# A hybrid decoder layer on 8 cores: one bias table with a mask added by TensorE, norm weights broadcast by GpSimd, and the last down piece in two halves

## The edit

Three things are changed. The bias table holds one column for each distance modulo 128 (128 x 8 x 128), VectorE reads it twice for the two key blocks, and a mask of 128 x 256 with 0 or -1e30 is added by TensorE as a product with the identity that opens each head's sum of scores. GpSimd makes the rounded copies of the mask and of the identity. The two post-norm weights arrive as four rows of 512 on partitions 0, 32, 64 and 96, and GpSimd broadcasts each to 128 partitions; the pair for the mixing part follows its multiply of the pooling weights, the pair for the end follows the first hidden tile. The last down piece is loaded, split and multiplied as two pieces of 512 columns.

```diff
--- before.py
+++ after.py
@@ -56,7 +56,9 @@
...
         PIECES += [("down", FF_TILES * (_g - 1) + c, COLS) for c in range(FF_TILES)]
-PIECES += [("down", c, COLS) for c in range(FF_TILES * (GROUPS - 3), FF_TILES * GROUPS)]
+LAST_DOWN = FF_TILES * GROUPS - 1
+PIECES += [("down", c, COLS) for c in range(FF_TILES * (GROUPS - 3), LAST_DOWN)] + [("down_half", h, HALF) for h in range(2)]
 PIECE = {(what, i): n for n, (what, i, _) in enumerate(PIECES)}
...
@@ -107,11 +109,16 @@
...
         logits = sb("logits", [P, HEADS, 2 * TOK])
-        bias = sb("bias", [P, HEADS, 2 * TOK])
+        bias = sb("bias", [P, HEADS, TOK])
+        mask_raw = sb("mask_raw", [P, 2 * TOK])
+        mask = sb("mask", [P, 2 * TOK], F32R)
+        ident_r = sb("ident_r", [P, P], F32R)
+        rows = sb("rows", [P, HALF])
         g_mix = x_raw[:, :, HALO, :]
-        g_last = bias[:, 4:8, :].rearrange("p h k -> p (h k)")
+        g_last = bias[:, :, :].rearrange("p h k -> p (h k)")
...
@@ -210,6 +219,8 @@
...
             what, i, _ = PIECES[n]
+            if what == "down_half":
+                return w_down[LAST_DOWN][:, HALF * i:HALF * i + HALF]
             return {"kv": w_kv, "u": w_u, "q": w_q, "out": w_out, "gate_up": w_gate_up, "down": w_down}[what][i]
...
@@ -245,6 +256,7 @@
...
                 load_piece(PIECE[("u", i)])
+            sp.dma_start(mask_raw[:, :], mask_rows).then_inc(mask_in, 16)
             sp.dma_start(bias[:, :, :], bias_rows).then_inc(bias_in, 16)
...
@@ -252,13 +264,7 @@
...
             sp.dma_start(scale_b[:, :], scale_rows).then_inc(scale_in, 16)
-            for n in range(PIECE[("out", 1)], PIECE[("out", 6)]):
-                load_piece(n)
-            sp.wait_ge(xt_full, 4)
-            sp.wait_ge(halo_squared, 2)
-            sp.dma_start(g_mix, g_rows[0].rearrange("p (h n) -> p h n", h=2)).then_inc(g_mix_in, 16)
-            for n in range(PIECE[("out", 6)], len(PIECES)):
+            for n in range(PIECE[("out", 1)], len(PIECES)):
                 load_piece(n)
...
@@ -269,10 +275,32 @@
...
             nc.gpsimd.memset(vv[:, :, :, :].bitcast(F32), 0.0).then_inc(zeros_ready, 1)
+            pool.wait_ge(small_in, 16)
+            nc.gpsimd.tensor_copy(ident_r[:, :], ident)
+            pool.wait_ge(mask_in, 16)
+            nc.gpsimd.tensor_copy(mask[:, :], mask_raw[:, :]).then_inc(mask_ready, 1)
             pool.wait_ge(wp_in, 16)
...
                                     ALU.mult).then_inc(wp_scaled, 1)
+            pool.wait_ge(rows_in, 16 * 4)
+            pool.wait_ge(xt_full, 4)
+            pool.wait_ge(halo_squared, 2)
+            pool.wait_ge(wp_scaled, 1)
+            for h in range(2):
+                if h == 1:
+                    pool.wait_ge(g_mix_ready, 1)
+                nc.gpsimd.partition_broadcast(g_mix[:, h, :], rows[32 * h:32 * h + 1, :]).then_inc(g_mix_ready, 1)
+            pool.wait_ge(logits_ready, HEADS)
+            pool.wait_ge(hid_ready, 1)
+            pool.wait_ge(g_mix_ready, 2)
+            for h in range(2):
+                if h == 1:
+                    pool.wait_ge(g_last_ready, 1)
+                nc.gpsimd.partition_broadcast(g_last[:, HALF * h:HALF * h + HALF],
+                                              rows[64 + 32 * h:64 + 32 * h + 1, :]).then_inc(g_last_ready, 1)
...
@@ -293,6 +321,8 @@
...
             act.dma_start(sm[:, :], small).then_inc(small_in, 16)
+            for i in range(4):
+                act.dma_start(rows[32 * i:32 * i + 1, :], g_rows[i:i + 1, :]).then_inc(rows_in, 16)
             act.wait_ge(cleared, 1)
...
@@ -451,8 +481,6 @@
...
                     high(FIRST_FFN + n)
-                if g == GROUPS - 6:
-                    act.dma_start(g_last, g_rows[1]).then_inc(g_last_in, 16)
                 hidden_hi(g)
...
@@ -560,8 +588,9 @@
...
                 nc.vector.tensor_tensor_reduce(
-                    out=logits[:, slot, :], in0=ps[:, BANK_SCORES[u][i // 2], 256 * (i % 2):256 * (i % 2) + 256],
-                    in1=bias[:, slot, :], scale=1.0, scalar=sm[:, SINKS + slot:SINKS + slot + 1], op0=ALU.add,
+                    out=logits[:, slot, :].rearrange("p (b k) -> p b k", b=2),
+                    in0=ps[:, BANK_SCORES[u][i // 2], 256 * (i % 2):256 * (i % 2) + 256].rearrange("p (b k) -> p b k", b=2),
+                    in1=bias[:, slot, :].unsqueeze(1).broadcast_to([P, 2, TOK]), scale=1.0, scalar=sm[:, SINKS + slot:SINKS + slot + 1], op0=ALU.add,
                     op1=ALU.max, accum_out=stat[:, u, 0, i:i + 1]).then_inc(logits_ready, 1)
...
@@ -635,7 +664,7 @@
...
-            dve.wait_ge(g_mix_in, 16)
+            dve.wait_ge(g_mix_ready, 2)
             dve.wait_ge(out_squared, 1)
...
@@ -704,7 +733,7 @@
...
-            dve.wait_ge(g_last_in, 16)
+            dve.wait_ge(g_last_ready, 2)
             dve.wait_ge(f_squared, 1)
...
@@ -797,10 +826,11 @@
...
                 for i in range(SLOTS_PER_UNIT):
+                    to = ps[:, BANK_SCORES[u][i // 2], 256 * (i % 2):256 * (i % 2) + 256]
+                    nc.tensor.matmul(to, ident_r[:, :], mask[:, :], start=True, stop=False)
                     for p in (HI, LO):
-                        last = nc.tensor.matmul(ps[:, BANK_SCORES[u][i // 2], 256 * (i % 2):256 * (i % 2) + 256],
-                                                q_t[:, SLOTS_PER_UNIT * u + i, :], kk[:, p, i % KV_HEADS, :],
-                                                start=p == HI, stop=p == LO)
+                        last = nc.tensor.matmul(to, q_t[:, SLOTS_PER_UNIT * u + i, :], kk[:, p, i % KV_HEADS, :],
+                                                start=False, stop=p == LO)
                 last.then_inc(scores_full, 1)
...
@@ -853,6 +883,7 @@
...
             last.then_inc(rs_tail_full, 1)
+            pe.wait_ge(mask_ready, 1)
             pe.wait_ge(kk_lo, 1)
...
@@ -936,7 +967,11 @@
...
                 return product(ps[:, BANK_DOWN[h], :], [hid_t[g % 3][:, p, P * c:P * c + P] for p in (HI, LO)], weights(n, h),
-                               (g, c) == (0, 0), (g, c) == (GROUPS - 1, FF_TILES - 1))
+                               (g, c) == (0, 0), False)
+            def last_product(h):
+                return product(ps[:, BANK_DOWN[h], :], [hid_t[(GROUPS - 1) % 3][:, p, P:2 * P] for p in (HI, LO)],
+                               weights(PIECE[("down_half", h)], 0), False, True)
...
@@ -967,12 +1002,13 @@
...
             pe.wait_ge(hid_lo, g + 1)
-            for c in range(FF_TILES):
-                await_lo(pe, PIECE[("down", FF_TILES * g + c)])
-                last = down_product(g, c, 0)
-            last.then_inc(down_full, 1)
-            for c in range(FF_TILES):
-                down_product(g, c, 1).then_inc(pieces_used, 1)
+            await_lo(pe, PIECE[("down", LAST_DOWN - 1)])
+            down_product(g, 0, 0)
+            await_lo(pe, PIECE[("down_half", 0)])
+            last_product(0).then_inc(down_full, 1)
+            down_product(g, 0, 1).then_inc(pieces_used, 1)
+            await_lo(pe, PIECE[("down_half", 1)])
+            last_product(1).then_inc(pieces_used, 2)
...
@@ -1004,12 +1040,18 @@
...
-def _bias_rows(rel_bias, core):
+def _bias_rows(rel_bias):
+    dist = (np.arange(TOK)[:, None] - np.arange(TOK)[None, :]) % TOK
+    return rel_bias[_buckets()[dist]][:, :, SLOT_HEADS].transpose(0, 2, 1)
+def _mask_rows(core):
...
     seen = (dist >= 0) & (dist < TOK) & ((core > 0) | (np.arange(2 * TOK) >= TOK)[None, :])
-    rows = rel_bias[_buckets()[np.clip(dist, 0, TOK - 1)]][:, :, SLOT_HEADS].transpose(0, 2, 1)
-    return np.where(seen[:, None, :], rows, np.float32(MASKED))
+    return np.where(seen, np.float32(0.0), np.float32(MASKED))
...
@@ -1034,7 +1076,8 @@
...
         "scale_rows": flat(np.broadcast_to(arr(pool_scale)[0], (P, POOL_WIDTH))),
-        "g_rows": flat(np.stack([np.broadcast_to(arr(g)[0], (P, D)) for g in (g_post_mix, g_post_ffn)])),
+        "g_rows": flat(np.concatenate([arr(g)[0] for g in (g_post_mix, g_post_ffn)]).reshape(4, HALF)),
+        "bias_rows": flat(_bias_rows(arr(rel_bias))),
         "w_kv": flat(w_in.reshape(2, 4, P, -1).transpose(0, 2, 1, 3)[..., 1024:1280].reshape(2, P, COLS)),
...
```

More of the change, by code:

```diff
@@ L91, with hybrid_layer @@
 BANK_DOWN = (2, 3)
-def hybrid_layer(nc, x_tok, small, consts, bias_rows, scale_rows, g_rows, w_kv, w_q, w_u, w_pool, w_out, w_gate_up,
+def hybrid_layer(nc, x_tok, small, consts, bias_rows, mask_rows, scale_rows, g_rows, w_kv, w_q, w_u, w_pool, w_out, w_gate_up,
                  w_down, out):
@@ L173, in hybrid_layer @@
         raw_in = [sem(f"raw_in{i}") for i in range(RAW)]
-        wp_in, scale_in, g_mix_in, g_last_in = sem("wp_in"), sem("scale_in"), sem("g_mix_in"), sem("g_last_in")
+        wp_in, scale_in, mask_in, rows_in = sem("wp_in"), sem("scale_in"), sem("mask_in"), sem("rows_in")
+        mask_ready, g_mix_ready, g_last_ready = sem("mask_ready"), sem("g_mix_ready"), sem("g_last_ready")
         stored = sem("stored")
@@ L1051 @@
```

(4 more changed lines are left out.)

## What the kernel has to compute

```python
def relative_bias_band(rel_bias):
    qi = jnp.arange(BLOCK)[:, None]            # BLOCK = 128
    kj = jnp.arange(2 * BLOCK)[None, :]
    dist = qi + BLOCK - kj
    ...
    in_window = (dist >= 0) & (dist < WINDOW)  # WINDOW = 128
    return bias, in_window

logits = jnp.einsum('bnqhgd,bnkhd->bnhgqk', qb, kb) * scale
logits = logits + bias[None, None]
logits = jnp.where(mask[None, :, None, None], logits, NEG_INF)
m = jnp.maximum(jnp.max(logits, axis=-1, keepdims=True), sink)
p = jnp.exp(logits - m)
...
mix = jnp.concatenate([pool_out, attn_out], axis=-1) @ w_out[l]
x = x + rmsnorm(mix, g_post_mix[l])
h = rmsnorm(x, g_pre_ffn[l])
f = (jax.nn.silu(h @ w_gate[l]) * (h @ w_up[l])) @ w_down[l]   # D_FF = 2816
x = x + rmsnorm(f, g_post_ffn[l])
```

## Baseline

| what | value |
|---|---|
| median time | 168.74 us |
| the profiled execution's own time | 168.89 us |
| its span, slowest core | 167.1 us (cores: 163.7 to 167.1 us) |
| TensorE busy | 151.5 us (91%) |
| VectorE busy | 135.3 us (81%) |
| ScalarE busy | 120.7 us (72%) |
| GpSimd busy | 2.3 us (1%) |
| bytes moved by DMA | 48.75 MB, mean 292 GB/s |
| granted TensorE clock, by core | 0.984 to 0.997 |
| chain that ended last | PE 48%; DMA 28%; ACT 10%; DVE 9%; issue 3% |
| raw piece, issue to landing | 18.0 us (gate and up), 18.6 us (down) |
| split, high part (L283, ScalarE) | x82, mean 1052 ns |
| split, low part (L477, VectorE) | x82, mean 1228 ns |

### Profiler output for the unedited kernel

How to read it: one execution, slowest core, us unless ns; L and a number is a source line. 1 busy time by engine, 2 the same in 40 slices (tenths; PEclk the granted TensorE clock), 3 DMA queues, 4 the chain that set the end, 5 groups by cost and what they waited for, 6 DMA issues and landing times.

```text
span 167.1 us, 2155 instructions; the slowest of 8 cores (163.7 to 167.1 us)
## 1 busy us (share of the span) xinstructions
PE 151.5 (91%) x742; PEld 122.3 (73%) x742; DVE 135.3 (81%) x199; ACT 120.7 (72%) x185; POOL 2.3 (1%) x6
## 2 busy tenths in 40 slices
PE   6399999988999979998999999999999899889960
PEld 6299986668888856767888888888887667768730
DVE  0178988995978789899998989898778878886943
ACT  3179866966966799999595959596667577767850
POOL 2000000030000000000000000000000000000000
PEclk9999999997899999999999999999999999999998
DMA  4999999999999999999999999999999999993003
GB/s 107 208 328 300 351 320 319 326 333 315 307 352 315 328 346 306 319 327 336 315 326 335 341 320 338 311 315 346 334 326 330 334 319 330 328 305 142 3 4 126
DMA packets 13819, 48.75 MB, mean 292 GB/s; under 512 B 1520, under 2 KB 1648, under 8 KB 13680
## 3 DMA queue, kind: packets, MB, share of 16 engines
q1 hardware_dynamic: 13520, 48.01, 88.9%
q10 hardware_dynamic: 288, 0.60, 1.3%
HBM read 48.08 MB, written 0.52 MB: 291 GB/s over the span
## 4 chain that ended last, share of the span: by engine, by line
PE 48%; DMA 28%; ACT 10%; DVE 9%; issue 3%; DVEq 0%; ACTq 0%
PE ps L725 13%; DMA raw<-w_down 12%; PE ps L727 12%; PE ps L726 12%; DMA raw<-w_gate_up 11%; DVE split L477 7%; ACT split L283 5%; DMA sm<-small 4%; PE ps L788 2%; PE ps L812 2%; PE ps L801 1%; PE ps L832 1%; ACT attn L419 1%; PE ps L774 1%; PE ps L879 1%
## 5 line engine op out<-in xcount | busy, mean ns | idle before, releaser
L477 DVE TENSOR_TENSOR split<-raw,split 128x1024 fp32r<-128x1024 f32 x82 | 98.3, 1228 | 10.6 <-ACT split L283 10.3
L283 ACT CAST split<-raw 128x1024 fp32r<-128x1024 f32 x82 | 83.4, 1052 | 13.3 <-DMA raw<-w_gate_up 6.6
L725 PE MATMUL ps<-split,attn 128*128 128x512 f32 x88 | 35.7, 406 | 0.2 <-DVE split L477 0.2
L727 PE MATMUL ps<-split,attn 128*128 128x512 f32 x88 | 34.5, 392 | 0.0
L726 PE MATMUL ps<-split,attn 128*128 128x512 f32 x88 | 34.3, 390 | 0.0
L725 PEld LDWEIGHTS ps<-split,attn 128*128 128x128 f32 x88 | 16.5, 188 | 4.8 <-DVE split L477 1.7
L727 PEld LDWEIGHTS ps<-split,attn 128*128 128x128 f32 x88 | 16.5, 188 | 3.7
L726 PEld LDWEIGHTS ps<-split,attn 128*128 128x128 f32 x88 | 16.6, 188 | 3.0
L725 PE MATMUL ps<-split,q_parts 128*128 128x512 f32 x32 | 13.1, 409 | 1.3 <-DVE q_parts L693 1.0
L727 PE MATMUL ps<-split,q_parts 128*128 128x512 f32 x32 | 12.5, 391 | 0.0
L726 PE MATMUL ps<-split,q_parts 128*128 128x512 f32 x32 | 12.5, 391 | 0.0
(11 more groups left out here) (123 smaller groups left out, 204.2 us busy)
## 6 DMA issues: line engine op xcount, KB each, us to landing
raw<-w_gate_up SPq DMA_DIRECT2D x44, 512.0 KB, 18.0
raw<-w_down SPq DMA_DIRECT2D x22, 512.0 KB, 18.6
raw<-w_out SPq DMA_DIRECT2D x8, 512.0 KB, 18.2
raw<-w_q SPq DMA_DIRECT2D x4, 512.0 KB, 13.2
raw<-w_u SPq DMA_DIRECT2D x4, 512.0 KB, 17.9
x_raw<-x_tok SPq DMA_DIRECT2D x2, 512.0 KB, 7.8
raw<-w_kv SPq DMA_DIRECT2D x2, 512.0 KB, 9.1
bias<-bias_rows SPq DMA_DIRECT2D x1, 1024.0 KB, 18.8
```

The lines of the kernel that those rows point to most:

```text
L283: nc.scalar.copy(part(n, HI), raw[:, n % RAW, 0:PIECES[n][2]]).then_inc(hi_by_act, 1)
L477: nc.vector.tensor_tensor(part(n, LO), raw[:, n % RAW, 0:PIECES[n][2]], part(n, HI).bitcast(F32), ALU.subtract).then_inc(lo_by_dve, 1)
L725: nc.tensor.matmul(to, x[HI], w[HI], start=start, stop=False)
L727: return nc.tensor.matmul(to, x[LO], w[HI], start=False, stop=stop)
```

## A guess before measuring

The prediction took TensorE and the weight stream as both full, with relief bounded by TensorE's waits. Terms -1.1 - 0.5 + 1.2 + 0.2 = -0.2, with 0.3 us more back, made -0.5 us: 168.2 us, range 167.1 to 169.5 us.

## On the chip

Change in run time: -1.2%.

The changed kernel takes 166.96 us, median of 5 runs (166.81 to 167.97), against 168.91 us for the kernel before in runs beside them; the ratio is 0.988, interval 0.984 to 0.992. It is 2.0 us faster, outside the predicted range of 167.1 to 169.5 us.

The account below looks back on a forecast made before the run.

Parts of the forecast that it names:

- That the stream could give back only 1.1 us, because TensorE has no more room: Feed-forward weight stream: ends 4.4 us earlier, but TensorE's 1.7 us of hidden-tile waits bound the relief; 1.1 us back.
- small waits: Small waits of TensorE that the earlier stream also shortens: 0.3 us more back.
- That TensorE and the stream run neck and neck: From 90 to 130 us DMA engines and TensorE are both full, so each alone has only little to give.
- That costs and savings add up: Whole kernel: savings of 1.1 and 0.5 us and costs of 1.2 and 0.2 us were summed to -0.2 us.
- The mask's products at 1.2 us: Scores: four mask matmuls per unit add 0.6 us twice, 1.2 us, where TensorE's work is the chain.
- GpSimd's hold on VectorE at 0.2 us: Between 70 and 75 us, VectorE on the chain: GpSimd's second pair of broadcasts can hold it, costing 0.2 us.
- The two costs together: Mask matmuls in the scores, 1.2 us, plus GpSimd holding VectorE, 0.2 us: 1.4 us as forecast.
- The halves of the last down piece at 0.5 us: Tail: VectorE has the first half's low part some 0.6 us sooner, so TensorE's products go on; 0.5 us back.
- The way to a slower kernel: Each broadcast holds VectorE 0.7 us (+1.4 us), the earlier stream gives nothing: 170.8 us; chance of slower 0.3.

## Looking back

### Why the prediction was wrong

The main cause of the gain is 1.43 MB less in a stream of weights that set the end. Between the second and the eleventh transpose of the hidden tile (one comes in each of the 11 feed-forward groups) the kernel took 73.69 us before and 70.29 us after, -3.40 us, and ScalarE's waits for pieces in that part fell from 10.3 us to none on the slowest core. With only the two norm tables left out of the old kernel (1.03 MB), that part took 70.32 us and the time was 0.987 of the old one's on the same chip; with the saved bytes loaded again in the new kernel, it took 72.32 us and the time was 1.012 of the old one's.

- **That the stream could give back only 1.1 us, because TensorE has no more room: this step failed.** The prediction had the saving right (1.43 MB, estimated at 4.4 us of stream; the last piece landed 3.6 us earlier) and then cut it to the waits for the hidden tile that the view of waits lists for TensorE, 1.7 us, of which it kept 1.1 us, with 0.3 us more for small waits: 1.4 us in all. The room was 3.4 us. A wait is counted there only from the modelled end of the last matmul on: between 131.99 us, the start of the last matmul ahead of the gap, and 132.97 us, the transpose, TensorE started nothing for 0.98 us, and the view gives 0.59 us. One of the three waits was also put at the start of the feed-forward part, but all three lay between 84 and 158 us.
- **That TensorE and the stream run neck and neck: read from the wrong stretches.** From 90 to 130 us TensorE for the most part still worked off pieces that had been buffered: on the slowest core six pieces had landed and waited for ScalarE's copy at 72 us, four at 90 us and none at 114 us. There the shortage began at about 123 us: two groups in a row took 9.6 us where 8.4 us is the pace of TensorE alone. The profile had said so: 28% of the chain was DMA, in the chain by time two transfers of 20.54 and 18.96 us reached ScalarE's copies at 123.95 and 146.38 us, and ScalarE had been idle 13.3 us ahead of its copies on the page.
- **That costs and savings add up: wrong in form.** The end goes by the later of the stream and TensorE. After the change TensorE is the later one on every core (70.3 to 70.4 us for the part). The stream's last piece landed 3.6 us earlier and the eleventh transpose came only 1.5 us earlier (151.7 against 153.2 us), so about 2 us of the stream's lead was left unused. That work added to TensorE is hidden while the stream is the later one would follow, but it was not settled. With the saved bytes loaded again, TensorE came to the second transpose with 1.5 us of added work behind it and needed 1.4 us less from there to the eleventh (72.32 and not 73.69 us), which fits hiding; but the old kernel's profile is from other runs, perhaps of another chip, and the kernel with the bytes loaded again came out slower than the old one. With the short bias table and the mask alone the old kernel kept its time (ratio 1.001, interval 0.995 to 1.007), which fits both hiding and plain adding.
- **The mask's products at 1.2 us: right in kind, a little large.** They cost 0.96 us on every core.
- **GpSimd's hold on VectorE at 0.2 us: right in kind, too small.** It is 0.50 us in the median (0.45 to 0.52 us over the cores), in one place, where a pair of broadcasts runs beside two splits that TensorE soon waits for (core 6, after):

```profile
74.48 2.81 DVE L505 TENSOR_TENSOR split<-raw,split 128x1024 fp32r<-128x1024 f32 x2
74.72 3.24 POOL L302 PARTITION_BROADCAST bias<-rows  x2 [20.08 <-DVE k_dup L717]
77.22 0.41 DVE L722 TENSOR_TENSOR q_parts<-ps,q_parts 128x256 fp32r<-128x256 f32 x1
77.69 0.50 PE L754 MATMUL ps<-split,q_parts 128*128 128x512 f32 x1 [1.23 <-DVE q_parts L722]
```

  The two splits took 2.35 us before and 2.81 us here (the first 1.22 us as ever, the second 1.68 us), and TensorE's wait behind them grew from 0.77 to 1.23 us. With the broadcasts taken out the stretch around them was 21.28 us again and not 21.77 us. The Trainium skill, GPSIMD Engine Reference, Specifications, says that GpSimd shares its interfaces to the on-chip memory with VectorE and that VectorE's instructions with two inputs from that memory contend; the split is such an instruction. The trace agrees.
- **The two costs together came out as forecast, 1.46 us against 1.4 us,** by two errors of opposite sign: that is luck.
- **The halves of the last down piece at 0.5 us: right.** They gave 0.40 us in the median, also when they were the only change (6.15 to 5.75 us from the eleventh transpose to the last matmul).
- **The way to a slower kernel**, with broadcasts that hold VectorE for 1.4 us and nothing back from the stream, did not come: the hold was 0.5 us and the stream gave 3.4 us.

The terms as measured are -3.40 - 0.40 + 0.96 + 0.50 = -2.3 us for the median core, and -2.0 us was measured for the slowest.

### What to carry to other kernels

Where a ring of buffers lies between the transfers and TensorE, judge the shortage at its end and not in the middle: compare the time of one group late in the stream with that of a full group, and look at the busy time of the weight loads and at the waits for DMA of the engine that reads the buffers (here ScalarE). TensorE's own waits showed 1.7 us of the 3.4 us here, and its matmul busy time still read 9.15 of 10 us. Then take the later of the two paths, and do not add their changes: saved bytes pay only until TensorE is the later one.

### What the runs showed of the hardware that was not expected

- Broadcasts in GpSimd's program delayed an ordinary instruction that stands ahead of them. The multiply of the pooling weights began at 32.1 to 34.4 us on the cores before, 33.1 to 39.3 us after the change, 31.6 to 32.9 us with GpSimd's two copies but no broadcast, and 30.0 to 32.5 us with mask products and broadcasts taken out. The profile calls the time in front of it "issue", with no engine or transfer to end it (GpSimd, core 6, after):

```profile
23.02 1.10 POOL L281 CAST mask<-mask_raw 128x256 fp32r<-128x256 f32 x1 [14.66 <-DMA mask_raw<-mask_rows]
39.33 1.26 POOL L284 TENSOR_TENSOR wp<-wp,scale_b 128x512 f32<-128x512 f32 x1 [15.20 <-issue]
52.20 2.44 POOL L294 PARTITION_BROADCAST x_raw<-rows  x2 [11.62 <-issue]
```

  On this core the multiply ended at 40.6 us and TensorE used its result at 40.9 us. With the mask's products out, TensorE of core 2 was early enough to wait 2.97 us for it. What fills the issue time stays open.
- The granted clock is worth 0.9 us in one stretch. From the pooling mixer's products to the first transpose of the new x every core of every kernel took one of two lengths: 19.7 us where the mean granted clock of the stretch was 1.00 of the 2.4 GHz level, and 20.5 to 20.7 us where it was 0.92 or 0.93, so that part of it was at 1.2 GHz. With the mask's products out, TensorE of core 2 waited for GpSimd and was busy 2.43 of 5 us, and its granted clock in the next 5 us was 0.67. All four cores that waited so took the longer time, but so did a core that had not waited, and two or three cores of each kernel without such waits. That the wait brought the lower clock is therefore not shown.
- The old kernel took 168.2 us on one chip and 166.8 us on another, and its median core spanned 164.8 and 163.5 us. With all its bytes and only the halves of the tail changed, the part from the second to the eleventh transpose took 70.65 us on the second chip in the median, near TensorE's own 70.3 us. So what a saving of bytes is worth in this kernel depends on the chip; how long that part takes there with the old kernel was not profiled.
